# A recurrent branch laid beside its projection and beside attention, in place of a stage of its own

## The chip, the cores and the metric

One core of a Trainium2 chip runs the whole layer as one program. Its engines are TensorE (PE in the profile; PEld are its weight loads), VectorE (DVE), ScalarE (ACT), GpSimd (POOL) and SyncE (SP), which only issues transfers here. Each engine works its own list of instructions in order and waits on semaphores. The metric is the device time of one execution in microseconds (us).

## The reference

One encoder layer over 2048 tokens of width 1024, all in float32. A joint projection feeds attention with a window of 128 and a recurrent branch; their outputs are normed, joined and projected, and a mixture of experts follows.

```python
h = rmsnorm(x, ln1[l])
proj = h @ w_in[l]                      # 1024 -> q 512, k 128, v 128, xr 512, gr 512
attn = windowed_attention(q, k, v, q_norm[l], k_norm[l], attn_sink[l], rel_bias)
xc = centred_depthwise_conv(xr, conv_w[l], conv_b[l])
lru = bidirectional_rglru(xc, lru_wa[l], lru_ba[l], lru_wi[l], lru_bi[l], lru_lambda[l])
lru = (lru * jax.nn.gelu(gr.astype(jnp.float32))).astype(x.dtype)
mixed = jnp.concatenate([rmsnorm(attn, out_norm_attn[l]),
                         rmsnorm(lru, out_norm_lru[l])], axis=-1)
x = x + mixed @ w_out[l]
h2 = rmsnorm(x, ln2[l]).reshape(B * S, D)
y = hierarchical_moe(h2, w_group[l], b_group[l], w_expert_router[l], b_expert_router[l],
                     w_gate[l], w_up[l], w_down[l])
```

The recurrence runs once forward and once backward in time over each of 512 channels, each direction with gates and decay of its own:

```python
    r = jax.nn.sigmoid(...)             # xc @ w_a + b_a, blocks of 64 channels
    i = jax.nn.sigmoid(...)             # xc @ w_i + b_i
    log_a = -LRU_C * r * jax.nn.softplus(-lam.astype(jnp.float32))[:, None, None]
    a = jnp.exp(log_a)
    u = jnp.sqrt(-jnp.expm1(2.0 * log_a)) * i * xc.astype(jnp.float32)[None]
    h_f = lax.associative_scan(_lin_combine, (a[0], u[0]), axis=1)[1]
    h_b = lax.associative_scan(_lin_combine, (a[1], u[1]), axis=1, reverse=True)[1]
    return h_f + h_b
```

## The kernel before

The layer function runs five stages one behind the other, with a barrier of all engines between them (L2065 to L2069 for the first ones): stage_project (L100), stage_lru (L683), stage_mix, stage_route, stage_experts. A product of two float32 arrays is made of three fast ones, hi by hi, hi by lo and lo by hi (L625 to L627), so each weight and each activation is split into a hi part (ScalarE) and a lo part (VectorE).

**stage_project** goes over 16 tiles of 128 tokens; `schedule` (L253) unrolls steps 0, 1, 2 and 15, 16, 17 and loops six times over two steps. Step t loads, norms and transposes x for the next tile (L347, L422, L555, L352, L427) and projects tile t on all 1792 columns: q (512), kv (256), xr (512), gr (512), in banks J_ps, 8 chunks of the inner dimension by 3 products each. In the same step it runs attention for block b = t-2, eight heads in turn: scores S (L650), bias added and row maximum (VectorE, L477, L482), exp (ScalarE, L394), three transposes (L583), their copy pT (VectorE, L464), the product with v (L593). Products of the projection stand between the heads on TensorE. Behind the last head the output row o_row is divided by its sum and normed (L527 to L540), and it is transposed (L565) in the next step. Norms of q and k run on all of ScalarE (squares), VectorE and GpSimd (L376 to L509, L97). xr and gr go to HBM row by row (L308, L310).

**The relative bias** needs a detour: eight rows of 512 are spread to 8 × 128 rows in HBM (L289, 2 MB written), and a skewed read brings them back (L292). Both stand on SyncE's queue with the loads of x and the stores of xr and gr behind them.

**stage_lru** has four steps, one for 128 channels over all 2048 tokens: xr and gr are read back and transposed, the convolution runs on VectorE (L999 to L1009), the gates on TensorE in float32 (L1091), sigmoids (L923, L928), exp and tanh (L875, L877), gelu (L906) and square root (L915) on ScalarE, the variance factor (L1022, L1026), u times xi (L1037) and the two scans (L1041, L1044) on VectorE; GpSimd does a², xi and the sum (L850, L856, L861). ScalarE's functions lie in several tables; a change between them shows as ACT_TABLE_LOAD.

## Time and profile before

| | us |
|---|---|
| median of 3 runs | 2065.4 (2064.43 to 2066.67) |
| the profiled execution | 2070.2 |
| its span (first to last instruction) | 2067.7 |
| attention loop and its tail (83 to 630) | 547 |
| recurrent stage (630 to 879) | 249 |
| mixing (879 to 1175) | 296 |
| experts and the rest (1175 to 2067) | 892 |

Over the span TensorE is busy 1774.5 us (86%), VectorE 1197.4 (58%), ScalarE 953.4 (46%), GpSimd 420.3 (20%). In the picture of the span in 40 slices of 51.7 us each, digits are tenths of the slice; the first stage takes slices 1 to 12, the recurrent stage 13 to 17:

```profile
PE   6499999999984434389996299999999999999997
DVE  5155555555553999833335466688884847546452
ACT  4132323232332665321111266688875857656462
POOL 1010101010100554320003522222122222222221
PEclk9799999999986776589997599999999999999999
```

PEclk is TensorE's granted clock in tenths of full speed. A time read in the trace belongs to the profiled execution, which took 4.8 us more than the median.

### The profile page before, as it was taken

The page shows a single profiled execution, that of the slowest core. Times are in us where ns is not written, and L with a number is a line of the kernel's source. Part 1 is how long each engine was busy: PE and PEld are TensorE (multiplying, and loading weights), DVE is VectorE, ACT ScalarE, POOL GpSimd, SP SyncE. Part 2 cuts the span into 40 slices and gives each one's busy share as a digit, 9 for nine tenths or more (in the row PEclk, how much of TensorE's full clock was granted, in tenths as well). Part 3 has the DMA queues.
Part 4 walks back from the last instruction along what each step waited for, and adds up shares of the span by engine and source line. Part 5 has one row for each costly group of instructions (what it writes and reads, how often), then busy time and mean ns, then how long its engine had stood idle before and what let it go on. Part 6 is the DMA issues. An engine that isn't in the chain of part 4 may idle for free. (4 is left out here: it accounts for less than half of the span.)

```text
span 2067.7 us, 30477 instructions
## 1 busy us (share of the span) xinstructions
PE 1774.5 (86%) x9798; PEld 1486.5 (72%) x9799; DVE 1197.4 (58%) x1741; ACT 953.4 (46%) x1346; POOL 420.3 (20%) x449
## 2 busy tenths in 40 slices
PE   6499999999984434389996299999999999999997
PEld 4488888888862213368885188888888888888886
DVE  5155555555553999833335466688884847546452
ACT  4132323232332665321111266688875857656462
POOL 1010101010100554320003522222122222222221
PEclk9799999999986776589997599999999999999999
DMA  7311111111004230265553678899996978857651
GB/s 204 88 36 47 43 49 41 51 41 51 31 31 118 54 95 41 81 217 202 186 197 124 181 269 285 277 349 367 367 366 203 340 242 290 283 181 243 226 168 36
DMA packets 176252, 346.30 MB, mean 167 GB/s; under 512 B 23368, under 2 KB 57704, under 8 KB 175432
## 3 DMA queue, kind: packets, MB, share of 16 engines
q1 hardware_dynamic: 159112, 302.40, 42.1%
q0 software_dynamic: 17104, 43.44, 8.6%
q8 instruction: 20, 0.33, 0.1%
q14 instruction: 16, 0.13, 0.0%
HBM read 284.91 MB, written 70.57 MB: 172 GB/s over the span
## 5 line engine op out<-in xcount | busy, mean ns | idle before, releaser
L1904 DVE TENSOR_TENSOR ring_w_lo<-ring_raw,ring_w_hi 128x1024 fp32r<-128x1024 f32 x380 | 444.9, 1220 | 120.5 <-ACT ring_w_hi L1854 120.5
L1854 ACT CAST ring_w_hi<-ring_raw 128x1024 fp32r<-128x1024 f32 x372 | 370.8, 1048 | 0.0
L625 PE MATMUL J_ps<-w_hi,h_hi 128*128 128x512 f32 (+1 forms) x496 | 213.7, 431 | 26.9 <-DVE q_row L495 26.3
L1972 PE MATMUL moe_U_ps<-ring_w_hi,moe_x_hi 128*128 128x256 f32 x752 | 215.0, 286 | 0.0
L1976 PE MATMUL moe_U_ps<-ring_w_hi,moe_x_lo 128*128 128x256 f32 x752 | 211.6, 281 | 0.0
L1975 PE MATMUL moe_U_ps<-ring_w_lo,moe_x_hi 128*128 128x256 f32 x752 | 211.2, 281 | 0.0
L394 ACT ACTIVATE att_buf<-att_buf,neg_max 128x384 f32<-128x384 f32 (+1 forms) x128 | 77.2, 603 | 251.2 <-DVE neg_max L482 251.2
L627 PE MATMUL J_ps<-w_hi,h_lo 128*128 128x512 f32 (+1 forms) x496 | 183.3, 369 | 0.0
L626 PE MATMUL J_ps<-w_lo,h_hi 128*128 128x512 f32 (+1 forms) x496 | 183.1, 369 | 0.0
L1972 PE MATMUL moe_G_ps<-ring_w_hi,moe_x_hi 128*128 128x512 f32 x376 | 149.7, 398 | 2.5 <-DVE moe_x_lo L1909 2.5
L1972 PE MATMUL moe_Y_ps<-ring_w_hi,moe_h_hi 128*128 128x512 f32 x376 | 151.6, 403 | 0.0
L1976 PE MATMUL moe_Y_ps<-ring_w_hi,moe_h_lo 128*128 128x512 f32 x376 | 149.7, 398 | 0.0
L1976 PE MATMUL moe_G_ps<-ring_w_hi,moe_x_lo 128*128 128x512 f32 x376 | 149.5, 397 | 0.0
L1975 PE MATMUL moe_G_ps<-ring_w_lo,moe_x_hi 128*128 128x512 f32 x376 | 149.5, 397 | 0.0
L1975 PE MATMUL moe_Y_ps<-ring_w_lo,moe_h_hi 128*128 128x512 f32 x376 | 148.4, 395 | 0.0
L1975 PEld LDWEIGHTS moe_U_ps<-ring_w_lo,moe_x_hi 128*128 128x128 f32 x752 | 141.6, 188 | 2.3
L1972 PEld LDWEIGHTS moe_U_ps<-ring_w_hi,moe_x_hi 128*128 128x128 f32 x752 | 141.5, 188 | 2.0
L1976 PEld LDWEIGHTS moe_U_ps<-ring_w_hi,moe_x_lo 128*128 128x128 f32 x752 | 141.5, 188 | 0.0
L625 PEld LDWEIGHTS J_ps<-w_hi,h_hi 128*128 128x128 f32 x496 | 94.6, 191 | 54.5 <-DVE q_row L495 28.3
L1794 POOL DMA_INDIRECT out<-moe_y_row,moe_add_row x49 | 80.4, 1640 | 220.9 <-ACT moe_y_row L1887 214.5
L1091 PE MATMUL A_ps<-xc,gates 128*128 128x512 f32 (+1 forms) x64 | 40.1, 785 | 98.5 <-DVE xc L1009 72.4
L1863 ACT CAST moe_h_hi<-moe_H_ps 128x256 fp32r<-128x256 f32 x94 | 35.0, 373 | 182.6 <-PE moe_H_ps L1994 182.6
(307 smaller groups left out, 3704.4 us busy)
## 6 DMA issues: line engine op xcount, KB each, us to landing
ring_raw<-in_w_gate SPq DMA_DIRECT2D x64, 1024.0 KB, 8.1
ring_raw<-in_w_up SPq DMA_DIRECT2D x64, 1024.0 KB, 8.2
ring_raw<-in_w_down SPq DMA_DIRECT2D x64, 1024.0 KB, 10.0
x_in<-in_x SPq DMA_DIRECT2D x16, 512.0 KB, 3.5
mix_x_in<-in_x SPq DMA_DIRECT2D x16, 512.0 KB, 5.2
out<-mix_x SPq DMA_DIRECT2D x16, 512.0 KB, 2.7
s_h<-mix_h SPq DMA_DIRECT2D x16, 512.0 KB, 2.9
s_xr<-xr_row SPq DMA_DIRECT2D x16, 256.0 KB, 2.0
```

What stands on the lines that cost most here:

```text
L394: nc.scalar.activation(p_buf[i % 2][:, c0:c1], s_buf[i % 2][:, c0:c1], ACT.Exp, bias=neg_max[:, i:i + 1], accum_out=exp_sum[:, i:i + 1]).t ...
L625: nc.tensor.matmul(out, h_hi[par][:, c, :], w_hi[:, c, lo:hi], start=c == 0, stop=False)
L626: nc.tensor.matmul(out, h_hi[par][:, c, :], w_lo[:, c, lo:hi], start=False, stop=False)
L627: last = nc.tensor.matmul(out, h_lo[par][:, c, :], w_hi[:, c, lo:hi], start=False, stop=c == DC - 1)
L1091: last = nc.tensor.matmul(bank[:, j * BANK:(j + 1) * BANK], gates[:, 2 * d + k, :], xc[:, bass.ds((c + 1) * S + j * BANK, BANK)], start=Tr ...
L1794: nc.gpsimd.indirect_dma_start(out=out, out_offset=bass.IndirectOffsetOnAxis(ap=add_row[1][:, 2:3], axis=0), in_=y_row[:, :], in_offset=No ...
L1854: nc.scalar.copy(w_hi[:, n, :], raw[:, n, :]).then_inc(w_hi_ready, 1)
L1863: nc.scalar.copy(h_hi[:, 2 * half:2 * half + 2, :], H_ps[half]).then_inc(h_hi_ready, 1)
L1904: nc.vector.tensor_tensor(w_lo[:, n, :], raw[:, n, :], w_hi[:, n, :], ALU.subtract).then_inc(w_ready, 1)
L1972: leading = nc.tensor.matmul(out, hi, w_hi[:, slot, cols], start=first, stop=False)
L1975: nc.tensor.matmul(out, hi, w_lo[:, slot, cols], start=False, stop=False)
L1976: return nc.tensor.matmul(out, lo, w_hi[:, slot, cols], start=False, stop=last)
```

## The change

stage_project and stage_lru become one stage, stage_branches (L104 of the changed kernel), in two parts with no barrier between.

1. **branch_schedule**, eight groups of 256 tokens and two steps of follow-up, all unrolled. A group projects its tokens on the xr and gr columns only, now with the weights as the fixed operand, so the result has channels on partitions and needs no transpose (8 blocks of 128 channels, 24 products of 256 columns each, L1085 to L1087). The group before it goes through convolution, gates of both directions, gelu, and the forward recurrence, which carries its state on from group to group (carry_f). h (hi and lo), gelu, the forward result, and for the backward half r and xi are stored to HBM.
2. **attention_schedule**, the steps of before for q, kv and attention. h is read back from HBM. Two steps take in one group of the recurrence's backward half, last group first (`lru_work`): exp, tanh and the squaring of a in the odd step, variance, square root, u, scans, sum with the forward half and product with gelu in the even one, and the split into hi and lo, the square sums (now on TensorE with a matrix of ones, into keep["lru_rev"]) and the stores in the odd step after it.

GpSimd's elementwise work of the recurrent stage moves to ScalarE and VectorE. Attention's bias step holds the negated scores' minimum, which drops the separate negation (L482 before). The spread of the bias rows is issued behind parameters, gates and the q and kv columns of the weights; stage_mix reads the square sums in reverse order.

The diff, cut to its core, in the order of the code: the two schedules and what belongs to which step, SyncE, ScalarE (branch, then attention), VectorE, TensorE, the removed stage, the mixing stage's read, the layer function.

```diff
-def stage_project(nc, io, scr, keep):
+def stage_branches(nc, io, scr, keep, w_lo_tail, w_out_raw, w_out_in):
...
+        def branch_schedule(step):
...
+            for g in range(NGRP + 2):
+                step(g, proj=g < NGRP, front=1 <= g <= NGRP, back=g >= 2, following=g < NGRP - 1)
+
+        def attention_schedule(eng, tile_step):
...
+        def lru_work(s, edge):
...
+            first = s.parity == 1 and edge != NT - 1
+            second = s.parity == 0 and edge != -2
+            third = s.parity == 1 and edge != -1
+            n = s.half if s.parity == 1 else s.half - 1
+            return n, first, second, third
...
+            def load_x(u):
+                if u >= 2:
+                    sp.wait_ge(xT_done, u - 1)
+                sp.dma_start(x_in[:, u % 2, :], io["x"][u * P:(u + 1) * P, :]).then_inc(x_loaded[u % 2], 16)
+
+            def store_h(u):
+                sp.wait_ge(h_ready, u + 1)
+                for n, name in enumerate(("h_hi", "h_lo")):
+                    sp.dma_start(scr[name][u * P:(u + 1) * P, :],
+                                 h_area[u // 2 % 2][:, n, u % 2, :].bitcast(F32)).then_inc(h_stored[u // 2 % 2], 16)
+
+            def store_group(name, buf, m, done):
...
             sp.dma_start(scr["bias"], bias_row[:, None, :].to_broadcast([HEADS, P, RELS])).then_inc(bias_spread, 16)
+            sp.dma_start(attn_gain[:, :], io["out_norm_attn"].to_broadcast([P, QW])).then_inc(consts, 16)
...
+            store_h(0)
+            store_h(1)
...
+                if following:
+                    store_h(2 * g + 2)
+                    if 2 * g + 4 < NT:
+                        load_x(2 * g + 4)
+                if front:
+                    sp.wait_ge(gelu_done, 2 * g)
+                    store_group("gelu", gel[:, :, :], g - 1, gel_stored)
+                if back:
+                    sp.wait_ge(scanned, LC * (g - 1))
+                    store_group("h_fwd", h_f[:, :, :], g - 2, hf_stored)
...
+                if following:
+                    square_x(2 * g + 3)
...
+                if following:
+                    high_h(2 * g + 2)
...
+                if back:
+                    act.wait_ge(var_ready, k + 1)
+                    nc.scalar.activation(u_t[:, :, :], u_t[:, :, :], ACT.Sqrt, bias=tiny[:, 0:1]).then_inc(root_ready, 1)
+                if proj:
+                    copy_xr(1)
+                if following and 2 * g + 4 < NT:
+                    square_x(2 * g + 4)
+                if g == 0:
+                    act.wait_ge(soft_abs, 1)
+                    nc.scalar.activation(soft[:, 1, :, :], soft[:, 0, :, :], ACT.Exp, scale=-1.0).then_inc(soft_exp, 1)
+                if front:
+                    gate(0)
+                    gate(1)
...
+                if following:
+                    high_h(2 * g + 3)
...
+                    gate(2)
+                    gate(3)
...
+                    if i == 1 and second:
+                        wait(act, var_ready, NGRP + n + 1)
+                        nc.scalar.activation(u_t[:, :, :], u_t[:, :, :], ACT.Sqrt, bias=tiny[:, 0:1]).then_inc(root_ready, 1)
...
+                    if i == 0 and second:
+                        wait(dve, aa_ready, NGRP + n + 1)
+                        wait(dve, th_ready, LC * (NGRP + n + 1))
+                        nc.vector.scalar_tensor_tensor(u_t[:, :, :], u_t[:, :, :], 1.0, r_f[:, :, :],
+                                                       ALU.add, ALU.mult).then_inc(var_ready, 1)
...
+                        wait(dve, root_ready, NGRP + n + 1)
+                        wait(dve, xi_in, 16 * (n + 1))
+                        nc.vector.tensor_tensor(u_t[:, :, :], u_t[:, :, :], xi_f[:, :, :], ALU.mult).then_inc(u_ready, 1)
...
+            def step(g, proj, front, back, following):
+                if not proj:
+                    return
+                h_hi, h_lo = h_part[g % 2]
+                for jj in range(2 * LC):
+                    cols = slice(jj * P, (jj + 1) * P)
+                    if jj == 0:
+                        pe.wait_ge(h_ready, 2 * g + 2)
+                    if g and jj % 2 == 0:
+                        if jj < LC:
+                            pe.wait_ge(xr_copied, 2 * (g - 1) + jj // 2 + 1)
+                        else:
+                            pe.wait_ge(gelu_done, 2 * (g - 1) + jj // 2 - 1)
+                    for c in range(DC):
+                        if g == 0 and jj == 0:
+                            pe.wait_ge(w_ready, c + 1)
+                        hi, lo = h_hi[:, :, c, :], h_lo[:, :, c, :]
+                        nc.tensor.matmul(branch_ps[jj], w_hi[:, c, cols], hi, start=c == 0, stop=False)
+                        nc.tensor.matmul(branch_ps[jj], w_hi[:, c, cols], lo, start=False, stop=False)
+                        last = nc.tensor.matmul(branch_ps[jj], w_lo[c][:, cols], hi, start=False, stop=c == DC - 1)
+                    last.then_inc(branch_mm, 1)
+                    if following and jj == 1:
+                        transpose_x(2 * g + 2)
+                    if following and jj == 5:
+                        transpose_x(2 * g + 3)
+                    if front and jj >= LC:
...
+                        project_q(2 * i, 2 * i + 2)
...
+                        project_kv(4 * i - 16, 4 * i - 12)
...
+                        sum_squares()
...
-def stage_lru(nc, io, scr, keep, w_out_raw, w_out_in):
...
-            nc.vector.tensor_scalar(keep["lru_sq"][:, :], keep["lru_sq"][:, :], 1.0 / LW, EPS,
+            nc.vector.tensor_scalar(keep["lru_sq"][:, :], keep["lru_rev"][:, ::-1], 1.0 / LW, EPS,
...
-        stage_project(nc, io, scr, keep)
...
-            stage_lru(nc, io, scr, keep, w_out_raw, w_out_in)
+            stage_branches(nc, io, scr, keep, w_lo_tail, w_out_raw, w_out_in)
```

**SyncE, start of the kernel.** The names are the target and source of each transfer. Before, from the last weight columns to the first tiles:

```order
L285 DMA v_all<-in_w_in 128x896 x2
L285 DMA att_buf<-in_w_in 128x896 x2
L285 DMA kT<-in_w_in 128x896 x2
L289 DMA s_bias<-o_row 1024x1x512
L292 DMA bias<-s_bias 128x8x384
L308 DMA s_xr<-xr_row 128x512
L310 DMA s_gr<-gr_row 128x512
L298 DMA x_in<-in_x 128x1024
```

After, from the q and kv columns to the load of x tile 4 (the left-out rows are constants and the stores of h of tiles 0 and 1):

```order
L407 DMA qkv_raw<-in_w_in 128x768 x8
L409 DMA s_bias<-u_t 1024x1x512
L410 DMA attn_gain<-in_out_norm_attn 128x512
...
L373 DMA s_h_hi<-h_area 128x1024
L373 DMA s_h_lo<-h_area 128x1024
L368 DMA x_in<-in_x 128x1024
```

The spread (s_bias) had one load and the stores of xr and gr behind it; it now has constants, six stores of h and the load of x tile 4 behind it, and 20 small transfers and 8 weight loads ahead of it.

**ScalarE, head 0 to 3 of an attention step in the loop.** att_buf is exp's row of 384 keys. Before:

```order
L372 CAST a_hi<-T_ps 128x512
L77 REGISTER_ALU
L394 ACTIVATE att_buf,exp_sum<-att_buf,neg_max 128x384
L77 ISA
L77 REGISTER_ALU
L376 ACTIVATE xr_row<-J_ps 128x512
L77 ISA
L347 ACTIVATE junk,x_sum<-x_in 128x1024
L77 REGISTER_ALU
L394 ACTIVATE att_buf,exp_sum<-att_buf,neg_max 128x384
```

After, the even one of the two steps:

```order
L711 ACTIVATE att_buf,exp_sum<-att_buf,neg_max 128x384
L81 REGISTER_ALU
L679 CAST a_hi<-T_ps 128x512
L682 ACT_TABLE_LOAD
L682 ACTIVATE u_t<-u_t,tiny 128x1024
L81 REGISTER_ALU
L711 ACT_TABLE_LOAD
L711 ACTIVATE att_buf,exp_sum<-att_buf,neg_max 128x384
```

The squares for the q norm (L376, into xr_row) and those of x no longer stand behind the first heads; the square root of u_t (1024 columns) and two table loads do.

**TensorE, the end of a loop step** (T_ps: transposes, J_ps: projection, or, in the changed kernel, also the copies of the former PT_ps and O_ps; S_ps: scores). Before:

```order
L650 MATMUL S_ps<-kT,qT 128x384
L77 REGISTER_ALU
L583 MATMUL PT_ps<-ident,att_buf 128x128 x3
L593 MATMUL O_ps<-v_all,att_buf 128x64 x3
L640 MATMUL T_ps<-ident,q_row 128x128 x4
L641 MATMUL T_ps<-ident,k_row 128x128
L625 MATMUL J_ps<-w_hi,h_hi 128x512
L626 MATMUL J_ps<-w_lo,h_hi 128x512
L627 MATMUL J_ps<-w_hi,h_lo 128x512
L625 MATMUL J_ps<-w_hi,h_hi 128x512
L626 MATMUL J_ps<-w_lo,h_hi 128x512
L627 MATMUL J_ps<-w_hi,h_lo 128x512
```

After, up to the next step's first products:

```order
L1171 MATMUL T_ps<-ident,q_row 128x128 x4
L1172 MATMUL T_ps<-ident,k_row 128x128
L81 REGISTER_ALU
L1121 MATMUL J_ps<-ident,att_buf 128x128 x3
L1131 MATMUL J_ps<-x_in,att_buf 128x64 x6
L342 REGISTER_ALU
L342 COMPARE_AND_BRANCH
L1201 MATMUL S_ps<-kT,qT 128x384
L1143 MATMUL J_ps<-h_area 128x512
L1144 MATMUL J_ps<-qkv_lo,h_area 128x512
L1145 MATMUL J_ps<-h_area 128x512
```

Before, nine products of 512 columns stood between the transposes of q and k and those of the last head's probabilities, and three more before its product with v. Now the step ends without products; the first ones stand behind the next step's first S, and the transposes of o_row behind 12 of them and a second S.

## Rows read from the trace of the kernel before

**Rows 1.** Windows by stage: from:to, length, busy (count) per engine, clock, DMA share, GB/s

```profile
core 0: us, PE busy (x) PEld busy (x) DVE busy (x) ACT busy (x) POOL busy (x), PEclk, DMA share, GB/s
0.00:49.00 49.00, 31.52 (x120) 23.32 (x122) 26.24 (x35) 21.44 (x29) 7.40 (x15) 0.93 0.72 212
49.00:83.00 34.00, 8.32 (x48) 7.01 (x47) 1.36 (x3) 2.65 (x6) 1.64 (x1) 0.69 0.50 107
83.00:584.00 501.00, 498.19 (x2843) 412.71 (x2843) 264.73 (x705) 154.10 (x406) 48.93 (x57) 0.99 0.12 43
584.00:630.00 46.00, 32.50 (x160) 24.48 (x160) 24.50 (x80) 13.75 (x41) 1.09 (x2) 0.72 0.09 35
630.00:879.00 249.00, 107.84 (x384) 67.84 (x384) 205.00 (x103) 128.71 (x92) 99.86 (x22) 0.67 0.26 79
879.00:1175.00 296.00, 232.59 (x1161) 195.44 (x1162) 107.38 (x202) 56.57 (x73) 57.05 (x70) 0.87 0.55 178
```

**Rows 2.** Windows, one tile step of the attention loop, same columns

```profile
341.80:376.52 34.72, 34.70 (x202) 28.81 (x201) 18.93 (x51) 11.03 (x29) 3.44 (x4) 1.00 0.13 45
```

**Rows 3.** Timeline of PE: start, length, engine, line, operation, count, idle before

```profile
346.43 0.28 PE L626 MATMUL J_ps<-w_lo,h_hi 128*128 128x256 f32 x1
347.60 0.28 PE L627 MATMUL J_ps<-w_hi,h_lo 128*128 128x256 f32 x1
355.41 1.09 PE L555 MATMUL T_ps<-ident,x_norm 128*128 128x128 f32 x8
366.17 0.86 PE L650 MATMUL S_ps<-kT,qT 128*128 x2
366.87 0.49 PE L583 MATMUL PT_ps<-ident,att_buf 128*128 128x128 f32 x3
367.20 0.78 PE L593 MATMUL O_ps<-v_all,att_buf 128*128 x6
367.81 0.61 PE L640 MATMUL T_ps<-ident,q_row 128*128 128x128 f32 x4
656.87 3.60 PE L1091 MATMUL B_ps<-xc,gates 128*128 128x512 f32 x8
```

**Rows 4.** Timeline of DVE and ACT, recurrent stage

```profile
697.36 2.28 DVE L1022 SCALAR_TENSOR_TENSOR u_t<-u_t,th_t 128x2048 f32<-128x2048 f32 x1
700.94 1.91 ACT L915 ACTIVATE u_t<-u_t 128x2048 f32<-128x2048 f32 x1 [1.55 <-DVE u_t L1026]
702.87 1.28 ACT L923 ACT_TABLE_LOAD   x1
703.14 4.42 DVE L1041 TENSOR_TENSOR_SCAN h_t<-a_t,u_t 128x2048 f32<-128x2048 f32 x1
704.16 1.11 ACT L923 ACTIVATE th_t<-A_ps,front 128x1024 f32<-128x1024 f32 x1
```

**Rows 5.** Page part 5: an ACT pass of 256 columns

```profile
L1863 ACT CAST moe_h_hi<-moe_H_ps 128x256 fp32r<-128x256 f32 x94 | 35.0, 373 | 182.6 <-PE moe_H_ps L1994 182.6
```

**Rows 6.** Timeline of SyncE's DMA issues, start of the kernel

```profile
25.07 0.86 SPq L289 DMA_DIRECT2D s_bias<-o_row  x1
70.03 0.39 SPq L292 DMA_DIRECT2D bias<-s_bias  x1
```

**Rows 7.** Windows and waits (total, times, longest) between those two issues

```profile
55.00:60.00 5.00, 2.32 (x21) 2.12 (x19) 0.00 (x0) 0.00 (x0) 0.00 (x0) 1.00 0.46 49
ACT xr_row L376 <- DMA s_gr<-gr_row: 29.6, 1, 29.6
```

**Rows 8.** Timelines at the first step with no projection, then a window

```profile
600.37 0.56 DVE L464 COPY att_buf<-PT_ps 128x384 f32<-128x384 f32 x1 [0.90 <-PE PT_ps L583]
604.92 0.48 DVE L477 CUSTOM_DVE_ANT_0 att_buf<-S_ps,bias,sink 128x256 f32<-128x256 f32 x1
584.37 1.12 PE L565 MATMUL T_ps<-ident,o_row 128*128 128x128 f32 x4 [2.35 <-DVE o_row L540]
585.00:590.00 5.00, 4.65 (x18) 3.49 (x17) 3.21 (x10) 2.49 (x7) 0.00 (x0) 0.50 0.28 105
```

More of the change, by code:

```diff
@@ new lines, in stage_branches, with over @@
+        a_t = sb("a_t", [P, LC, GRP])
+        u_t = sb("u_t", [P, LC, GRP])
+        h_f = sb("h_f", [P, LC, GRP])
+        gel = sb("gel", [P, LC, GRP])
+        def over(first, then):
+            with nc.sbuf_tensor(*first) as earlier:
+                pass
+            later = sb(*then)
+            return earlier, later
+        qkv_raw, qkv_lo = over(("qkv_raw", [P, DC, QKV], F32), ("qkv_lo", [P, DC, QKV], F32R))
+        r_b, out_hi = over(("r_b", [P, LC, GRP], F32), ("out_hi", [P, LC, GRP], F32R))
@@ L365, in tile_step @@
+            branch_schedule(step)
+            def tile_step(s, proj, attn, edge, previous):
                 t, par = s.t, s.parity
@@ new lines, in tile_step @@
+                    if i == 2 and third:
+                        wait(act, sq_mm, n)
+                        nc.scalar.activation(sq, h_b[:, :, :], ACT.Square).then_inc(squared, 1)
+                    if i == 3 and first:
+                        wait(act, r_in, 16 * (n + 1))
+                        wait(act, scanned, LC * (NGRP + n))
+                        for j in range(LC):
+                            nc.scalar.activation(a_t[:, j, :], r_f[:, j, :], ACT.Exp,
+                                                 scale=params[:, j, LAM + 1:LAM + 2]).then_inc(a_ready, 1)
@@ L556, in transpose_x, with gate_products @@
                 last.then_inc(xT_done, 1)
+            pe.wait_ge(ident_in, 16)
+            transpose_x(0)
+            pe.wait_ge(bucket_in, 32)
+            nc.tensor.matmul(S_ps[0][0:HEADS, :], table[:, :], onehot, start=True, stop=True).then_inc(bias_mm, 1)
+            transpose_x(1)
+            def gate_products(m, j):
+                if m == 0 and j == 0:
+                    pe.wait_ge(gates_in, 16 * 8)
+                    pe.wait_ge(bias_masked, 2)
+                pe.wait_ge(conv_done, LC * m + j + 1)
+                for d, read in enumerate((gates_f, gates_b)):
+                    if m or j:
+                        pe.wait_ge(read, 2 * (LC * m + j))
+                    for k in range(2):
+                        last = nc.tensor.matmul(S_ps[d][:, k * GRP:(k + 1) * GRP], gates[:, 2 * d + k, j, :], xc[:, j, :],
+                                                start=True, stop=True)
+                    last.then_inc(gate_mm, 1)
@@ new lines, in project_q @@
+                def project_q(start, end):
+                    if start == 0:
+                        wait(pe, h_in[par], 32 * (s.half + 1))
+                        wait(pe, q_scaled, t)
+                    for c in range(start, end):
+                        if edge == -2:
+                            pe.wait_ge(q_ready, c + 1)
+                        nc.tensor.matmul(Q_ps[:, :], h_hi[:, c, :], q_hi[:, c, :], start=c == 0, stop=False)
+                        nc.tensor.matmul(Q_ps[:, :], h_hi[:, c, :], q_lo[:, c, :], start=False, stop=False)
+                        last = nc.tensor.matmul(Q_ps[:, :], h_lo[:, c, :], q_hi[:, c, :], start=False, stop=c == DC - 1)
+                    if end == DC:
+                        last.then_inc(q_mm, 1)
@@ new lines, in project_kv @@
+                def project_kv(start, end):
+                    if start == 0:
+                        wait(pe, h_in[par], 32 * (s.half + 1))
+                        wait(pe, k_scaled, t)
+                        wait(pe, v_ready, t)
+                    for c in range(start, end):
+                        if edge == -2:
+                            pe.wait_ge(kv_ready, c + 1)
+                        nc.tensor.matmul(KV_ps, h_hi[:, c, :], kv_hi[:, c, :], start=c == 0, stop=False)
+                        nc.tensor.matmul(KV_ps, h_hi[:, c, :], kv_lo[:, c, :], start=False, stop=False)
+                        last = nc.tensor.matmul(KV_ps, h_lo[:, c, :], kv_hi[:, c, :], start=False, stop=c == DC - 1)
+                    if end == DC:
+                        last.then_inc(kv_mm, 1)
```

1232 lines of the change are left out of this document (598 added, 634 removed).

## The prediction

> **What bounds the kernel now.** I read the windows by stage first [rows 1]: the span of 2067.7 us falls into a start (49), a gap in the first tiles (34), the attention loop (501), its tail (46), the recurrent stage (249), the output mixing (296) and the experts behind 1175 (892). The change touches what lies ahead of 879 us; mixing and experts read the same arrays. In the attention loop TensorE is busy 498.19 of 501 us. One step of 128 tokens takes 34.72 us with TensorE busy 34.70 of them at full clock, VectorE 18.93, ScalarE 11.03 [rows 2]: a matmul taken out of the loop is time taken out, and there is cover for VectorE and ScalarE work. In the recurrent stage VectorE is busy 205 of 249 us, TensorE 108. So the stage has little for TensorE, and the loop has no room in it. The question is what the sum of both costs when they lie beside each other.
>
> **What leaves.** The recurrent stage: 249 us, all of them on the path. From each attention step: 48 products of 512 columns (the xr and gr columns) and 8 transposes of x. Products of 256 columns start every 0.117 us at full clock (346.43 to 347.60 holds ten), those of 512 every 0.233; 8 transposes take 0.93 (8 × 0.117; the row says 1.09 with its tail) [rows 3]. 48 × 0.233 + 0.93 = 12.1 of 34.7 us.
>
> **What comes: the branch groups.** Eight groups of 256 tokens. TensorE per group: 8 × 24 products of 256 columns, 22.5; two blocks of x transposes, 1.9; 16 gate products of 256 columns. Four of 512 took 3.60 us with the last one's tail, each recorded as two passes [rows 3], so 0.86 for one of 512 without it and 0.43 for one of 256, 6.9 in all. Together 31.3. ScalarE per group: 24 passes of 256 columns (16 sigmoids, 4 exp, 4 tanh) at 0.373 [rows 5], 6 of 1024 at about 1.0 (half of 1.91 for 2048), 4 of 512 at 0.6, and four table loads of 1.28 [rows 4]: 9.0 + 6.0 + 2.4 + 5.1 = 22.5. VectorE: an elementwise pass of 1024 is half of 2.28, a scan of 256 an eighth of 4.42 [rows 4]; 16 conv steps of 256 at 0.4, 4 scans at 0.55, 8 passes at 1.15: about 18. Both fit below 31.3, but two orders cost something. ScalarE has square_x(2g+4) ahead of the gates' sigmoids and their table load; the x tile lands only some 18 us into the group, and gate(1) on TensorE then waits about 1.6 us. I take 33 for groups 2 to 5, 31.5 for group 1, 31.4 for group 6 and 29.4 for group 7 (no x transposes), and 2 for cold spots.
>
> **The start.** Group 0 ends at about 45: the same 31.5 us of TensorE work as before in 49 [rows 1], with fewer bytes to wait for. Then comes the step that costs most. The spread of the bias row to HBM (2 MB) is issued at 25.07 before, and the load behind it leaves SyncE at 70.03 [rows 6]: 45 us. While it runs, the DMA engines are 0.46 busy at 49 GB/s [rows 7], and 2 MB at 49 GB/s are 43 us. A store that stands behind it, of gr_row, keeps ScalarE waiting 29.6 us [rows 7]. In the changed kernel the spread is issued after the parameters, the gates and the qkv columns, at some 39 us, and behind it on the same queue stand the first h stores and x tile 4. group 1 needs h of tile 3, and ScalarE's copy of it, high_h(3), stands behind square_x(4), which waits for x tile 4 (VectorE's mean_x(4) stands ahead of low_h(3) likewise). As the row of the held store stands, the x tile lands some 5 us after the spread's end, at 84 to 89, and group 1 starts at about 93 instead of 47: 46 us idle. The bounds are 47 (nothing held) and 93; I take 93, nearest to the 29.6 us wait. The Trainium skill (DMA: Bandwidth & Descriptors, Rules for kernel authors) says that a DMA whose outermost dimension is below 16 keeps to that many engines, and (Queues, rings and completion order) that each engine takes its descriptors in ring order; the source here has 8 partitions, and the trace agrees with 0.46 of 16 engines and with the held store. By that rule the value 93 stands; without it the sum is 46 us lower. Branch end: 93 + 31.5 + 4 × 33 + 31.4 + 29.4 + 2 = 320.
>
> **The turn to attention.** 16 us until the last group's first gate block (the VectorE and ScalarE tail of a group, 8, q_lo of 8 × 0.6, conv 3); 18 for gates, kv and q of tile 0 in turn, partly at the lower clock; then the q and k chain (ScalarE's sigmoids, exp, tanh and squares 9, VectorE's u and scans 3.4, norms 5.4, transposes and qT 2.7); then 10 for tile 1's products and 3.5 for its k chain. 16 + 18 + 20.5 + 10 + 3.5 = 68; these are partly estimates from the rows of passes above, so the bounds are wide, 52 (ScalarE's chain hidden under q and kv) and 80. Attention's step 2 begins at 388.
>
> **One pair of steps.** With 22.1 us of TensorE work in 128 tokens the chain of a step is no longer covered. From the pT copy of the last head to the next step's first bias operation 4.55 us pass (600.37 to 604.92) [rows 8]; before, other products lay there, now two S products and 12 of q (4.1). Then S, bias, exp and transpose of head 0 1.8; heads 2 to 5 at 3.0 each (S 0.70 less the overlap, six products 1.4, three transposes 0.33, PV 0.61 [rows 3]); sum of squares 1.65; heads 6 and 7, which have no products as cover, 2.25 and 1.8; q and k transposes 0.6 and the last head 1.55. Odd step: 4.55 + 1.8 + 12.0 + 1.65 + 2.25 + 1.8 + 0.6 + 1.55 = 26.2. TensorE works 23.8 of them (22.1 and the 1.65); the other 2.4 are a wait on o_row, at its transposes in the turn. Even step: no squares (−1.65); ScalarE loads the sqrt table, runs sqrt over 1024, and loads exp again ahead of head 1's exp (1.28 + 1.0 + 1.28, of which 1.2 is covered), +2.4; VectorE's 1024-wide add, product and scans between the heads, +2.6: 29.6. Then the clock: a wait of 2.35 us on o_row was followed by a granted clock of 0.50 over 585 to 590 [rows 8], that is 1.2 instead of 2.4 GHz, for some 6.5 us. The even step has such a wait: +3.4 us; the odd one, in part, +0.8. Pair: 60.0. Bounds: 55.8 at full clock, 66 with three drops. Seven pairs: 420, end at 808; steps 16 and 17 with no products 46.5 (before: 46 [rows 1]), and 6.5 until the mixing starts, as it reloads its tiles: 861.
>
> The Trainium skill (ScalarE: Activation LUTs, What ACT_TABLE_LOAD costs) puts a switch of tables at 1.28 us and 1.38 of draining, 2.66 together. The trace has 1.28, begun 0.02 us after the pass before ended (700.94 + 1.91 to 702.87), and the next activation starts 1.29 after the load [rows 4]; by the page the two loads of a pair would be 2.8 us dearer, by the row they are not.
>
> **The sum.** 861 instead of 879: −18. 2067.7 − 18 = 2049.7 of span, 2.5 around it, 2052.2 for a profiled execution. The profiled one before took 2070.2 us, 4.8 over the median of 2065.4, so the median forecast is 2047.
>
> **Rivals.**
> 1. Full clock through the attention stage. For it: the clock is 0.99 over the whole loop before [rows 1], and the waits at the turn of a step are 2.4 us, no longer than one. Against it: one wait of just this length took it down. 7 × 4.2 = 29 us less: 2018. 14%.
> 2. The spread holds nothing: x tile 4 passes it. Speaks for it: other engines are idle (0.46 busy). Against it: the held store. 46 less: 2001. 9%.
> 3. Slower: the clock falls three times in a pair, after the turn of each step and after the sqrt wait of the even one, each 6.5 us at half clock, 3.3 us. The price is 6 us a pair over my sum, 42 in all: 2089. It decides from a pair of 62.6 on ((879 − 388 − 53) / 7). For it: the stretches 630 to 879 at 0.67 and 584 to 630 at 0.72 [rows 1], where TensorE was busy 43% and 71%. 17%.
> 4. The forward half is not hidden: x tiles and sigmoids come late, groups 2 to 6 take 37. 4 × 4 + 5.6 = 22 more: 2069. For it: ScalarE's long in-order list with four table loads; against: 22.5 of 31 us. 13%.
> 5. The tables drain before they load: each load in the attention stage costs 1.38 us more, 14 of them, 19 us: 2066. The rows speak against it (0.02 us between pass and load). It is the page's figure of above. 2%.
>
> **How the numbers follow.** The main case has 45% and its own range 2030 to 2062 (turn 52 to 80, groups 31.4 to 35, pair within 1.5 us). About ±0.2%, 4 us, is what a measurement of this kernel can tell from no change. Faster by more: 42 of the 45, the 14 and the 9, 1 of rival 4's 13: 0.66. Within: 2 + 6 of rival 4, 2 of rival 5: 0.10. Slower: the 17, 6 of rival 4, and 1: 0.24. The range reaches from 2008 (about half of rivals 2 and 1's lower part are left out) to 2086 (half of rival 3 is left out): 2 in 10 outside.
>
> **What the profile after would show.** Right: TensorE idle from about 47 to 93 with a DMA share near 0.5; groups of 31 to 33 us at clock 1.00; the turn at 320; pairs of 60 us with waits on o_row near 2.4 us and clock 0.5 behind some of them; a first mixing operation at about 861. Wrong: group 1 starting before 60; pairs over 62.6; groups over 35 with waits on ScalarE's sigmoids or on x; an added gap around the table loads. Most uncertain are the pair (7 times counted) and the spread.

## The result and the profile after

The changed kernel takes 2076.4 us (median of 5 runs, 2074.0 to 2080.3), the kernel before in the same measurement 2064.4 (2060.4 to 2066.7): a ratio of 1.0064, interval 1.0045 to 1.0083. It is slower by 12 us, where 18 us less had been forecast. The windows of the changed kernel, cut at the points that the prediction's sum used (length, busy time and count of TensorE, its weight loads, VectorE, ScalarE and GpSimd, then granted clock, DMA share, GB/s), answer to [rows 1]:

```profile
0.00:49.70 49.70, 32.88 (x226) 29.48 (x227) 20.88 (x24) 18.33 (x23) 8.46 (x19) 1.00 0.73 213
49.70:101.40 51.70, 0.01 (x1) 0.00 (x0) 5.40 (x27) 5.34 (x12) 0.55 (x1) 0.52 0.51 108
101.40:338.90 237.50, 224.28 (x1664) 216.18 (x1664) 118.11 (x230) 149.36 (x258) 7.74 (x13) 0.98 0.40 147
338.90:406.90 68.00, 30.49 (x139) 25.78 (x139) 33.15 (x60) 40.23 (x72) 4.82 (x5) 0.72 0.42 159
406.90:834.00 427.10, 373.75 (x2114) 307.99 (x2115) 269.61 (x642) 186.08 (x452) 39.97 (x41) 0.89 0.29 99
834.00:892.50 58.50, 38.71 (x182) 30.13 (x181) 31.84 (x81) 20.74 (x51) 1.66 (x3) 0.73 0.13 46
892.50:2073.40 1180.90, 1089.37 (x6244) 946.25 (x6244) 675.47 (x818) 631.46 (x772) 262.61 (x352) 0.97 0.74 245
```

Read against the sum of the prediction:

| point | forecast | measured | length forecast | length measured | miss |
|---|---|---|---|---|---|
| group 1 starts | 93 | 101.4 | 93 | 101.4 | +8.4 |
| last branch product ends | 320 | 338.9 | 227 | 237.5 | +10.5 |
| attention step 2 begins | 388 | 406.9 | 68 | 68.0 | 0 |
| step 16 begins | 808 | 834.0 | 420 | 427.1 | +7.1 |
| mixing begins (before: 879) | 861 | 892.5 | 53 | 58.5 | +5.5 |

The misses add up to 31.5 us, from −18 to +13.5 at the mixing stage; the medians show +12. What follows the mixing stage's start took 1188.7 us before and 1180.9 after in these two executions, and 1180 to 1188 in the other kernels of this study, none of which changes it (e5 and e15 left aside, see experiment 5): single executions scatter there by that much, so stages are compared ahead of it, and whole kernels by their medians.

**The start.** SyncE's issues (start, length of the issue):

```profile
31.59 6.17 SPq L407 DMA_DIRECT2D qkv_raw<-in_w_in  x8
37.80 0.86 SPq L409 DMA_DIRECT2D s_bias<-u_t  x1
38.72 17.38 SPq L410 DMA_DIRECT2D attn_gain<-in_out_norm_attn  x1
56.15 4.65 SPq L411 DMA_DIRECT2D sink<-in_attn_sink  x1
...
88.00 1.21 SPq L368 DMA_DIRECT2D x_in<-in_x  x1
```

Behind the spread not even the issuing goes on: six transfers of constants (256 KB and less) hold SyncE from 38.7 to 79.7. x tile 4 leaves at 88 and is there at 93.9. Then comes what the forecast had not seen, in the timeline of ScalarE, VectorE and TensorE (in brackets the idle time before, and what ended it):

```profile
93.90 1.06 ACT L552 ACTIVATE junk<-x_in 128x1024 bf16<-128x1024 f32 x1 [55.84 <-DMA x_in<-in_x]
94.95 0.19 ACT L634 ACTIVATE soft<-soft 128x8 f32<-128x8 f32 x1
95.18 0.17 DVE L769 TENSOR_SCALAR soft<-soft 128x8 f32<-128x8 f32 x1 [60.40 <-ACT soft L634]
...
99.88 0.17 DVE L781 TENSOR_SCALAR params<-soft 128x8 f32<-128x8 f32 x1
100.16 1.21 DVE L745 TENSOR_TENSOR h_area<-T_ps,h_area 128x1024 fp32r<-128x1024 f32 x1
101.42 0.58 PE L1085 MATMUL J_ps<-h_area,w_hi 128*128 128x256 f32 x1 [51.72 <-DVE h_area L745]
```

The exp for the decays (L634) stands behind square_x(4) on ScalarE, VectorE's chain of small operations (95.18 to 100.05) behind that exp, and the lo part of h, for which TensorE waits, behind the chain.

**The groups.** Waits of TensorE from 101 to 339 (total, times, longest):

```profile
PE S_ps L1064 <- ACT xi_f L600: 13.2, 7, 3.6
```

The transposes of x at 109.59, 142.79, 179.67, 214.13, 248.01 and 281.84 mark the groups: 33.2, 36.9, 34.5, 33.9 and 33.8 us. ScalarE in group 3 (between its two rows lies a table load), and TensorE's wait for its sigmoids:

```profile
194.03 1.06 ACT L552 ACTIVATE junk<-x_in 128x1024 bf16<-128x1024 f32 x1 [5.62 <-DMA x_in<-in_x]
196.50 0.47 ACT L598 ACTIVATE r_f<-S_ps,params 128x256 f32<-128x256 f32 x1
197.48 1.97 PE L1064 MATMUL S_ps<-xc,gates 128*128 128x256 f32 x8 [2.91 <-ACT xi_f L600]
```

**The pairs.** Waits of TensorE from 406 to 834:

```profile
PE J_ps L1121 <- ACT att_buf L711: 24.4, 13, 2.9
PE J_ps L1131 <- DVE att_buf L909: 13.5, 14, 1.4
PE T_ps L1171 <- issue: 12.4, 13, 1.6
```

The first is the wait for head 1's or head 6's exp, both in even steps, the second the last product with v, the third the q and k transposes (1.5 us in an even step, 0.45 in an odd one). o_row is not among them. ScalarE in an even step, then TensorE behind it and at the end of the same step:

```profile
533.32 1.28 ACT L682 ACT_TABLE_LOAD   x1
534.61 1.15 ACT L682 ACTIVATE u_t<-u_t,tiny 128x1024 f32<-128x1024 f32 x1
535.78 1.28 ACT L711 ACT_TABLE_LOAD   x1
537.08 0.61 ACT L711 ACTIVATE att_buf<-att_buf,neg_max 128x384 f32<-128x384 f32 x1
```

```profile
537.84 0.55 PE L1121 MATMUL J_ps<-ident,att_buf 128*128 128x128 f32 x3 [2.64 <-ACT att_buf L711]
...
551.58 0.55 PE L1121 MATMUL J_ps<-ident,att_buf 128*128 128x128 f32 x3 [1.07 <-ACT att_buf L711]
554.28 1.09 PE L1171 MATMUL T_ps<-ident,q_row 128*128 128x128 f32 x4 [1.54 <-issue]
```

```profile
550.00:555.00 5.00, 2.40 (x15) 1.78 (x14) 4.86 (x12) 1.42 (x4) 0.70 (x1) 0.90 0.32 96
555.00:560.00 5.00, 4.49 (x20) 4.00 (x19) 3.37 (x8) 0.58 (x2) 0.00 (x0) 0.50 0.67 211
```

In 550 to 555 TensorE is busy for 2.4 of 5 us, and behind it the granted clock is 0.50, 1.2 GHz. This drop behind the end of an even step comes in all seven pairs. Others come in some of them only: behind the wait for head 1's exp (from 475.5, 598.5, 663 and 782.5) and behind the end of an odd step (from 407, 462 and 649.5). Two whole pairs, from one even step's q and k transposes to the next one's, the first with one drop and the second with three, then the last two of those three:

```profile
495.35:554.28 58.93, 51.31 (x307) 42.31 (x307) 38.83 (x93) 26.80 (x65) 5.79 (x6) 0.94 0.32 106
616.31:679.63 63.32, 55.50 (x306) 45.61 (x307) 39.02 (x93) 26.88 (x65) 5.79 (x6) 0.87 0.29 99
```

```profile
649.50:653.00 3.50, 3.50 (x11) 2.67 (x11) 1.21 (x5) 0.88 (x3) 0.56 (x1) 0.51 0.00 0
663.00:666.50 3.50, 3.50 (x11) 2.60 (x10) 1.44 (x3) 1.02 (x3) 0.00 (x0) 0.53 0.45 142
```

Of the six whole pairs, two have one drop (58.9 and 59.0 us), two have two (62.0 and 62.1) and two have three (63.3 and 64.7).

### The profile page after: what moved, and what is told of

Same layout as the page of the kernel before. It is cut to its first block and busy times, and to the rows that moved or that the text cites. A ratio compares the mean times of both kernels' runs of the same rounds, so it can differ in the third digit from the quotient of the medians.

```text
span 2073.4 us, 32517 instructions
## 1 busy us (share of the span) xinstructions
PE 1789.5 (86%) x10566; PEld 1555.8 (75%) x10567; DVE 1154.5 (56%) x1879; ACT 1051.5 (51%) x1640; POOL 325.8 (16%) x433
## 5 line engine op out<-in xcount | busy, mean ns | idle before, releaser
L1085 PE MATMUL J_ps<-h_area,w_hi 128*128 128x256 f32 x512 | 152.3, 297 | 55.2 <-DVE h_area L745 54.1
L1086 PE MATMUL J_ps<-h_area,w_hi 128*128 128x256 f32 x512 | 145.5, 284 | 0.0
L1085 PEld LDWEIGHTS J_ps<-h_area,w_hi 128*128 128x128 f32 x512 | 98.9, 193 | 57.3 <-DVE h_area L745 54.7
L1131 PE MATMUL J_ps<-x_in,att_buf 128*128 (+1 forms) x736 | 112.3, 294 | 13.8 <-DVE att_buf L909 13.7
L1201 PE MATMUL S_ps<-kT,qT 128*128 (+2 forms) x256 | 121.0, 560 | 0.5 <-issue 0.5
L1131 PEld LDWEIGHTS J_ps<-x_in,att_buf 128*128 128x128 f32 x736 | 107.2, 218 | 16.4 <-DVE att_buf L909 16.4
```

The lines of the kernel that those rows point to most:

```text
L1085: nc.tensor.matmul(branch_ps[jj], w_hi[:, c, cols], hi, start=c == 0, stop=False)
L1086: nc.tensor.matmul(branch_ps[jj], w_hi[:, c, cols], lo, start=False, stop=False)
L1131: last = nc.tensor.matmul(O_ps[:, i * HD:(i + 1) * HD], pT_buf[i % 2][:, c, :], v_all[:, bass.ds((b - 1 + c) * KW + g * HD, HD)], start=c ...
L1201: nc.tensor.matmul(S_ps[i % 2][:, c0:c1], qT[par][:, i, :], kT[:, bass.ds(k0 + c0, c1 - c0)], start=True, stop=True).then_inc(scores_done, 1)
```

## Experiments

In the tables "idle" is TensorE's wait behind group 0, "mixing" the start of the mixing stage, and "stretch" the time from the q and k transposes of step 2 to those of step 15 (6.5 pairs), all from the profiled execution; the changed kernel has 51.7, 892.6 and 399.7. The kernel before, timed along with them in three series, took 2064.4 (e1 to e4), 2064.4 (e5 to e8) and 2062.6 us (e12 to e15).

**1. A faster spread.** By the DMA engines' share of 0.46, the spread runs on few of them. Edit, the same in e3 to the kernel before:

```diff
-            sp.dma_start(scr["bias"], bias_row[:, None, :].to_broadcast([HEADS, P, RELS])).then_inc(bias_spread, 16)
+            sp.dma_start(scr["bias_rows"], bias_row).then_inc(bias_kept, 16)
+            sp.wait_ge(bias_kept, 16)
+            sp.dma_start(scr["bias"].rearrange("h p r -> p h r"),
+                         scr["bias_rows"][None, :, :].to_broadcast([P, HEADS, RELS])).then_inc(bias_spread, 16)
```

> The changed kernel, but the bias row goes to HBM once (16 KB) and is spread from there to the 8 x 128 rows by a transfer whose outermost dimension is the 128 rows, on the same queue at the same place. Theory A (the slow spread alone keeps x tile 4 and with it group 1 waiting): TensorE's idle time of 51.7 us behind group 0 shrinks to 5 to 20 us, and the kernel takes 2035 to 2045 us instead of 2076. Rival B (the wait is the queue itself: weights, stores of h and small transfers behind group 0): the idle time stays over 40 us and the kernel stays within 8 us of 2076.

> The kernel before with the same faster spread as in e1. If the spread costs the kernel before as much as its trace suggests (TensorE busy 8.3 of the 34 us from 49 to 83), it gains 20 to 26 us: 2038 to 2044 us. Then the change costs about the same with the spread out of the way, and its loss lies elsewhere. If it gains under 8 us, the spread weighs on the changed kernel alone, and is the cause of its being slower.

| kernel | median | ratio to before | idle | mixing |
|---|---|---|---|---|
| e1: changed kernel | 2052.3 | 0.9937 (0.9920 to 0.9954) | 20.2 | 863.9 |
| e3: kernel before | 2037.1 | 0.9870 (0.9854 to 0.9887) | | 849.1 |

In the kernel before, the issue of the spread and that of the load behind it lie 8.9 us apart instead of 45 [rows 6]:

```profile
31.86 0.63 SPq L292 DMA_DIRECT2D s_bias<-s_bias_rows  x1
40.73 0.40 SPq L296 DMA_DIRECT2D bias<-s_bias  x1
```

e1 gains 24 us where theory A had 31 to 41, and 20 us stay idle, theory A's upper bound: the slow spread is a part of the idle time and not all of it. e3 gains 27, a little more than the 20 to 26 expected. So the spread costs both kernels about the same, and the change without it costs 2052.3 − 2037.1 = 15 us: the slow spread is a cost of either kernel and no reason for the change being slower.

**2. The queue or the engines.** The slow spread as it was, issued by GpSimd behind the root of x tile 2:

```diff
-            sp.dma_start(scr["bias"], bias_row[:, None, :].to_broadcast([HEADS, P, RELS])).then_inc(bias_spread, 16)
+                if u == 2:
+                    pool.wait_ge(bias_masked, 2)
+                    nc.gpsimd.dma_start(scr["bias"], bias_row[:, None, :].to_broadcast([HEADS, P, RELS])).then_inc(bias_spread, 16)
```

> The changed kernel with the slow spread as it is (8 source partitions, 2 MB), but issued by GpSimd on its own queue. Theory C (what holds the x tile is the order within SyncE's queue): x tile 4 lands by 45, group 1 starts by 55, the kernel takes 2030 to 2040 us. Rival D (the transfer engines on which the spread sits are full, whichever queue the next transfer comes from): group 1 starts after 85 and the time stays above 2065.

2075.2 us (ratio 1.0054, 1.0037 to 1.0070), idle 48.0 us. SyncE's queue has no spread in it any more, and its issues stall all the same:

```profile
31.65 34.90 SPq L407 DMA_DIRECT2D qkv_raw<-in_w_in  x8
```

Rival D holds: the issue of the eight weight loads takes 34.9 us instead of 6.2 with the spread on another queue, so the order within one queue is not what makes the spread hold the others. The edit moved the spread in time as well: GpSimd issued it at 30.1 us, ahead of the eight weight loads and not behind them as before (37.8), and x tile 4 still stands behind these loads in SyncE's list. How much of the 48.0 us is the engines and how much this order, e2 alone does not tell. The Trainium skill (DMA: Bandwidth & Descriptors, Issuing engines are not separate DMA queues) says that transfers end up on the same 16 engines whoever starts them; the stalled issues and the 48.0 us agree.

**3. x tiles ahead of the spread.** The slow spread again, x tile 4 loaded ahead of the q and kv columns, tile 5 ahead of the spread; squares and mean of tile 2g+4 behind h of tile 2g+3:

```diff
+            load_x(4)
             for c in range(DC):
                 sp.dma_start(qkv_raw[:, c, :], io["w_in"][c * P:(c + 1) * P, 0:QKV]).then_inc(qkv_in[c], 16)
+            load_x(5)
             sp.wait_ge(bias_masked, 2)
...
                 if following:
                     high_h(2 * g + 3)
+                    if 2 * g + 4 < NT:
+                        square_x(2 * g + 4)
```

> The changed kernel with the slow spread as it is, but x tiles 4 and 5 loaded ahead of it and the squares and mean of tile 2g+4 behind h of tile 2g+3. Theory A (what the spread holds is x tile 4 and nothing else): group 1 starts by 55 and the time is 2076 less 47 less 17: about 2012 us. Rival B (the spread then holds what comes next, the stores of h, which the copies of h of group 2 wait for, and ScalarE's exp of group 0, which waits for the spread's end): the idle time moves into group 1 or 2, and half or more of the gain is gone, 2035 us or more.

2048.1 us (0.9933, 0.9914 to 0.9951), mixing at 866.2. Group 1 starts at once (TensorE has no wait between the groups), and the wait comes in it. TensorE waits for gelu's reading of its bank, and ScalarE, ahead of gelu, for the store of h:

```profile
PE J_ps L1087 <- ACT gel L624: 36.7, 1, 36.7
```

```profile
ACT h_area L563 <- DMA s_h_lo<-h_area: 39.7, 1, 39.7
```

Rival B: 28 us of the 64 that theory A promised, and e4, whose order differs a little, has 17 by itself. Where the spread is slow, taking one transfer out of its way finds the next one.

**4. ScalarE's squares behind the gates.**

```diff
-                if following and 2 * g + 4 < NT:
-                    square_x(2 * g + 4)
...
                 if front:
                     gate(0)
                     gate(1)
+                if following and 2 * g + 4 < NT:
+                    square_x(2 * g + 4)
```

> The changed kernel, but ScalarE squares x tile 2g+4 behind the sigmoids of gate blocks 0 and 1 instead of ahead of them. Theory A (the late x tile delays the sigmoids, and TensorE's gate products wait for them, 13.2 us in all, one of these waits with a lower clock behind it): groups 2 to 6 shrink by 2 to 3 us each, the branch part by 10 to 13, 2063 to 2067 us. Rival B (only the wait moves, to h of the next group): within 3 us of 2076.

2059.2 us (0.9979, 0.9969 to 0.9989), mixing at 873.9: 17 us less than the changed kernel, more than theory A. From 1.0064 to 0.9979 one pass in another place changes the sign. TensorE's waits for the sigmoids fall from 13.2 to 3.1 us:

```profile
PE S_ps L1064 <- ACT xi_f L600: 3.1, 6, 0.5
```

The transposes of x now lie 31.5 and 32.3 us apart, and those from group 1 to the last 174.6 instead of 186.3 us: 11.7 of the 17. The rest is the start: idle 44.9 instead of 51.7, because the exp of the decays and VectorE's chain no longer stand behind x tile 4.

**5. No tables in attention, and a clock held up.** e5 has `ACT.Square` for `ACT.Sqrt` in the attention part. With it the branch's values, and so the experts' choice of tokens, are others; the stretch alone is to be read. e6 has idle transposes (fillers, whose result nobody reads) in the places where TensorE waits; e15 has both. The edit of e6:

```diff
+                def fill(i, count):
+                    wait(pe, neg_ready, 8 * b + i + 1)
+                    for _ in range(count):
+                        nc.tensor.transpose(S_ps[i % 2][:, 0:P], ident[:, :], ident[:, :])
...
+                    if attn and proj and i == 2 and second:
+                        fill(1, 18)
+                    if attn and proj and i == 7:
+                        fill(6, 6)
...
+                    if attn:
+                        fill(7, 10)
                     transpose_qk()
```

> The changed kernel, where ScalarE squares u_t in the even attention step instead of taking its square root, so that no table is loaded there (the value computed is another; the size of the pass is the same). Theory A (two loads of 1.28 us each stand between head 0's and head 1's exp, and TensorE waits 2.6 us for that exp): 2.4 us in each of seven steps, 17 in all, 2057 to 2061. Rival B (each load also drains for 1.38 us): twice that, 2040 to 2045. Rival C (the loads hide, the wait comes from the chain of bias, exp and sqrt itself): within 5 us of 2076.

> The changed kernel with idle transposes of the identity on TensorE where it waits in an attention step: 18 ahead of head 1's probabilities in the even step, 6 ahead of head 6's and 10 ahead of the q and k transposes in both. Theory A (waits of 1 to 2.6 us at the end of a step take TensorE's clock to 1.2 GHz, and the following 7 to 10 us run at half speed): the mean granted clock between 411 and 830 goes from 0.89 to over 0.97, a pair from 61.9 to 57 to 58 us, and the kernel takes 2045 to 2056 us. Rival B (the clock falls for the long-lived lower load of these steps, or the waits set the pace and a faster TensorE only waits more): within 8 us of 2076.

> Fillers and squares for the square root together; what is computed in the recurrent branch is another then, so only the stretch of attention is to be read. From the transposes of q and k in step 2 to those in step 15 the changed kernel took 399.7 us, with the fillers 381.2, with no table loads 379.4. Theory A (the two are separate costs, a lower clock and a wait): 399.7 - 18.5 - 20.3 = 361 us. Rival B (the waits for the tables are what pulls the clock down, so the costs overlap): 370 us or more.

| kernel | median | stretch | clock in it |
|---|---|---|---|
| changed | 2076.4 | 399.7 | 0.89 |
| e5, no tables | (2023.1) | 379.4 | 0.90 |
| e6, fillers | 2061.5 (ratio 0.9988, 0.9972 to 1.0003) | 381.2 | 0.99 |
| e15, both | (2016) | 374.2 | 1.00 |

```profile
430.70:830.40 399.70, 352.23 (x1993) 289.88 (x1994) 251.48 (x597) 176.07 (x428) 37.64 (x39) 0.89 0.29 101
```

```profile
434.60:815.80 381.20, 351.94 (x2311) 297.27 (x2310) 251.01 (x597) 175.78 (x428) 37.70 (x39) 0.99 0.31 105
```

e6: the same busy time with 318 more products in it, and 18.5 us less in all, 2.8 a pair. This is theory A, though a pair takes 58.6 us instead of 57 to 58 and the whole kernel is 5 us over its range. The fillers that do nothing give back more than they take. They do take something: from the step's last S to the q and k transposes 5.07 us pass in an even step and 3.40 in an odd one, 4.64 and 2.48 in the changed kernel. Over the stretch's six even and seven odd steps that is 6 × 0.43 + 7 × 0.92 = 9.0 us. So the lower clock costs the changed kernel about 18.5 + 9.0 = 27.5 us over the stretch, 4.2 a pair; this is an estimate.

e5: without the tables the stretch is 20.3 us shorter, 3.1 a pair. In an even step head 1's transposes stand 4.84 to 5.07 us behind the step's third S in the changed kernel and 2.04 to 2.24 in e5, on average 2.75 less; six times that is 16.5 of the 20.3. The kernel's 2023 says nothing: from the first product of the mixing on it takes 1152.4 us, the changed kernel 1177.6.

e15: 374.2 where the sum of both would be 361. The number is rival B's, but the traces do not show its mechanism. In e6 the 18 fillers of the even step lie inside the wait for head 1's exp. With no tables this wait is gone, and the fillers are work in the way of head 1. The third S of an even step, the fillers and head 1's transposes in e15, then the same S and transposes in e5:

```profile
524.80 0.81 PE L1206 MATMUL S_ps<-kT,qT 128*128 x2
526.83 2.13 PE L1187 MATMUL S_ps<-ident 128*128 128x128 f32 x18
528.80 0.49 PE L1121 MATMUL J_ps<-ident,att_buf 128*128 128x128 f32 x3
...
591.03 0.81 PE L1201 MATMUL S_ps<-kT,qT 128*128 x2
593.26 0.55 PE L1121 MATMUL J_ps<-ident,att_buf 128*128 128x128 f32 x3
```

4.00 us pass in e15, in all six even steps, and 2.17 on average in e5: 11 of the 13 us by which e15 misses the sum are the fillers' own time. That the tables' waits pull the clock down is borne out little by e5, where the mean clock is 0.90 instead of 0.89. No run has fillers only where a wait is left, and so none shows how far the two costs overlap.

On the table load itself the rows after agree with [rows 4]: the pass starts 0.01 us after the load's end (533.32 + 1.28 to 534.61). The Trainium skill (ScalarE: Activation LUTs, What ACT_TABLE_LOAD costs) puts 1.38 us of draining beside each load. By that figure two loads would cost 5.3 us of a pair, an estimate; e5 took away 3.1 with them, and the rows show no idle time on ScalarE around them.

**6. The turn to attention.** The last group's convolution, u and scans ahead of the split of the q weights on VectorE, gelu and square root ahead of it on ScalarE (two blocks moved, nothing else).

> The changed kernel, where the last group's convolution, u and scans run ahead of the split of the q weights on VectorE, and gelu and the square root ahead of it on ScalarE. Theory A (the split, 5.4 us on VectorE and 5.0 on ScalarE, stands on the path of the turn): TensorE's 16 us wait for the convolution shrinks to 10 or 11 and attention begins 5 us earlier, 2070 to 2073 us. Rival B (the q products then wait for the split): within 2 us of 2076.

2074.8 us (1.0049, 1.0030 to 1.0068), less by 1.7, within the scatter of the runs and so rival B's time, outside theory A's 2070 to 2073. In the trace TensorE's wait for the convolution falls as theory A had it, from 16.0 to 10.7, and the first q and k transposes come 91.0 us behind the last group's transposes of x instead of 95.0:

```profile
PE S_ps L1064 <- DVE xc L832: 10.7, 1, 10.7
PE T_ps L1171 <- DVE k_row L999: 21.1, 2, 18.3
```

The wait of 18.3 for the norm of k stayed; it is the larger one. The 4 us of the trace do not show in the medians.

**7. Together.** e8 is e1 with e4. e12 has the faster spread, the turn, and the order of experiment 3. e13 is e12 with the fillers.

> The edits of e1 and e4 together. Theory A (with the faster spread, h of tile 3 no longer waits for x tile 4, so the idle time behind group 0 goes altogether, while the later groups gain as in e4): group 1 starts by 53, and the time is 2076 - 24 - 17 = 2035 or lower by up to 12, 2023 to 2035 us. Rival B (the two edits share a gain, since part of e4's came from the start): 2037 to 2042, no better than the kernel before with the faster spread (2037.05).

> Faster spread (e1), the turn (e7), x tiles 4 and 5 loaded ahead of the q and kv columns and ahead of the spread, and ScalarE's squares and VectorE's mean of x tile 2g+4 behind h of tile 2g+3. In e8 TensorE was still idle about 20 us behind group 0, since high_h(3) stood behind square_x(4) there too. Theory A (that order and the place of the load make up the rest of the idle time): group 1 starts by 55, the time is 2031.8 less 16 to 20 less 2 for the turn, 2010 to 2014 us. Rival B (the engines that carry spread, weights and stores are busy until about 60 whatever the order): group 1 starts after 62, 2022 to 2030 us.

> The kernel of e12 with the fillers of e6. If the clock in the attention part is independent of the branch part, the gain of e6 (15 us on its own) comes on top: 1995 to 1999 us. If not, it stays within 5 us of e12.

| kernel | median | ratio to before | idle | mixing |
|---|---|---|---|---|
| e8 | 2031.8 | 0.9839 (0.9819 to 0.9858) | 16.1 | 847.7 |
| e12 | 2011.8 | 0.9764 (0.9744 to 0.9784) | 4.5 | 822.7 |
| e13 | 1997.9 | 0.9697 (0.9676 to 0.9718) | | 807.9 |

e8 reaches theory A's time, but not its start: its edit left square_x(4) ahead of high_h(3), and TensorE idled 16.1 us. e12, inside theory A's 2010 to 2014, shows that this order and the place of the load were the rest:

```profile
49.70:101.40 51.70, 47.20 (x362) 46.17 (x362) 21.02 (x45) 28.26 (x48) 1.65 (x3) 0.97 0.60 220
```

TensorE is busy 47.2 of the 51.7 us in which the changed kernel had it idle. e13 takes off another 14 us, as e6 had by itself (15). It is 3.0% faster than the kernel before. The fair comparison is with the kernel before with its own spread mended (2037.1): e12 is 25 us faster than that, e13 39. So the change does gain once the spread, the orders at the start and in the groups and the turn are mended.

## Why the prediction was wrong

The range held the time, but the direction was wrong: forecast 2047, 18 us less, measured 2076.4, 12 us more. No single step turned it. Four of five terms were too small, all on one side, by 31.5 us together, against a gain of 18 that was the difference of two sums of some 860 us.

- **The start** (93, measured 101.4). The step "x tile 4 lands some 5 us after the spread's end, and group 1 starts at about 93" had the right mechanism and missed by 8.4 us. The tile lands at 93.9 and not by 89, as the constants and stores of h ahead of it issue slowly, and behind it stands the decays' chain of 5 us on VectorE, which was left out because it stands in no loop. The stated reason for the hold, order within one queue, is at best a part of it: e2 moved the spread to another queue and 48.0 us stayed. Rival 2, x tile 4 passing the spread, would not have brought its 46 us either: in e14, with the tile ahead of the spread, the next transfer waits.
- **The groups** (33; group 1 33.2 where 31.5 was forecast, groups 2 to 5 36.9, 34.5, 33.9 and 33.8). The step "gate(1) on TensorE then waits about 1.6 us" named the right wait and under-sized it: 2.9 us in group 3, 3.6 at most, with a mean clock of 0.88 from 156 to 170. e4 took most of it away (13.2 to 3.1 us), and 11.7 us of the branch part with it. This is rival 4, in its cause and about half of its price of 22.
- **The turn** (68, measured 68.0). The total agrees; its largest waits are 16.0 for the convolution, as reckoned, and 18.3 for the norm of k. The other terms of that sum were not measured one by one, so the exact 68 is in part luck.
- **The pairs** (60.0, measured 427.1 / 7 = 61.0). The step "the other 2.4 are a wait on o_row" fails: the loop has no such wait. TensorE's waits, 53 us over seven pairs, lie at head 1's exp behind the tables, ahead of head 6's, at the q and k transposes and ahead of the last product with v. (34.7 less 12.1 is also 22.6 us of work, not the 22.1 that the step used; the 26.2 is added up from other terms and does not change.) The prices are near: the tables' wait 2.75 us (e5) instead of 2.4, the clock about 4.2 as forecast, by the estimate from e6. What is short is the plain step. The even step from 524.11 to 554.28, at full clock, takes 30.2 us instead of 29.6; an odd one in e6, at full clock, 27.9, less the fillers' 0.9, 27.0 instead of 26.2. That is 1.4 a pair. Rival 3's three drops in a pair do occur, in two of six pairs (63.3 and 64.7 us), but not in all; the mean of 61.0 stays below its deciding 62.6.
- **The tail** (53, measured 58.5). Steps 16 and 17 were taken over from before at 46.5, at a clock that is about the same (0.72 before, 0.73 now); but step 16 too has a square root with its tables. TensorE waits 3.76 us for one exp there:

```profile
843.63 0.55 PE L1121 MATMUL J_ps<-ident,att_buf 128*128 128x128 f32 x3 [3.76 <-ACT att_buf L711]
```

The chance of 0.66 for faster was too high for a sum of this kind. A pair off by 1 us is 7 us, a group by 2 us is 16; together they are larger than the gain of 18, and the terms were read as work plus one wait each, which leaves out the waits that nobody has looked for yet.

## What to carry to other kernels

When a stage is dissolved into others, count each in-order engine's list from the point of the one transfer that comes last: a pass that waits for it holds all that stands behind (one square moved behind four sigmoids was worth 17 us here). A transfer with a small outermost dimension (8 here) can hold up the others, whichever queue they come from; mend its shape, as its place alone only moved the wait on (e14). And once a loop that was bound by TensorE has waits of 1 to 3 us, price its clock as well: idle work in these waits gave 18.5 us here, nearly as much as removing the table loads (20.3). Put such work only where a wait is left, or its own time comes on top, as in e15.

## What was not expected of the hardware

- A spread of 2 MB from 8 partitions takes 45 us, 49 GB/s; from HBM to HBM with 128 as the outermost dimension the load behind it could go 8.9 us later. While the slow one runs, single small transfers take about 4.7 us each to issue on SyncE, and with it on GpSimd's queue the issue of eight weight loads took 34.9 us.
- 318 idle transposes raised the granted clock from 0.89 to 0.99 over 400 us and made the stretch 18.5 us shorter, with TensorE's busy time unchanged (352.2 and 351.9 us).
- The clock does not fall alike in each pair of steps: the same loop body has one, two or three drops, and a pair takes from 58.9 to 64.7 us with them.
- The same fillers are free in a wait (head 1's transposes 4.85 us behind the third S with 18 of them and without) and cost 1.8 to 2.0 us where the wait is gone (e15 against e5).
